# Retention's input projection by fifteen block products in ten chunks by head, one weight sum of each made by GpSimd

## The chip, the core and the metric

The kernel runs on one core of a Trainium2 chip. The metric is the time of one execution in microseconds of device time; the time before is the median of three runs.

## What is computed

Two layers of a backbone over 384 tokens (128 of context, 256 latent ones, three tiles of 128) with a width of 1024. Layer 0 mixes by convolution and attention, layer 1 by retention, and each is followed by a mixture of 16 experts. The change touches the input projection of layer 1 and the retention that uses it:

```python
def mix_retention(h, rope, states, in_w, decay_fwd, decay_bwd, out_w):
    q, k, v, g_f, g_b = jnp.split(h @ in_w, SPLIT1, axis=-1)
...
    y_f, s_f = retention_chunkwise(q, k, v, log_gamma_f, s0_f)   # 8 heads, 128 keys, 256 values each
    y_b, s_b = retention_chunkwise(jnp.flip(q, 2), jnp.flip(k, 2), jnp.flip(v, 2), log_gamma_b, s0_b)
...
    mixed = jax.nn.silu(g_f) * head_rms(y_f) + jax.nn.silu(g_b) * head_rms(y_b)
    return mixed @ out_w, (s_f, s_b)
```

The widths of q, k, v and the two gates are 1024, 1024, 2048, 2048 and 2048. All of it is float32.

## The kernel before

The kernel is one program in which every engine's instructions are written out by hand, with semaphores between them. hT holds the normalised activations, transposed: eight blocks of 128 of the width by 384 tokens. The projection of layer 1 has 16 steps of 512 columns (`q0`, `q1`, `k0`, `k1`, `v0` to `v3`, `f0` to `f3`, `b0` to `b3`, the last two being the gates of the two directions, two heads of values in each step). `q0` is made plainly, for each token tile eight products of 128x128 by 128x512. In the other 15 steps tile 0 is made plainly (L668), and tiles 1 and 2 together by the scheme of Strassen and Winograd: seven products instead of eight, each four times 128x128 by 128x256 (L1117). A float32 product appears as two instructions in the trace, so a product of this kind has eight. For it VectorE makes four sums of weights per step (`term`, L2283) and adds up the products, which ScalarE has copied in part (L1576, L1578), by L2289 to L2304.

The list `RET`, made by `plan_retention`, sets the order of TensorE's work: `job` is one tile of a step, `turn` transposes q and k, and for each head `A` makes the scores and the states, `B` the outputs by value and state, `C` the transposes of the mixed head; `out` and `half` are the output projection (L1098), four inputs of two heads with six products each. ScalarE and VectorE walk the same list in its order, VectorE with the `C` events moved ahead. In a `C` VectorE takes the reciprocal of the root (L2377), multiplies by the gates (L2382) and adds the two directions (L2386, `mix_ready`); TensorE waits for that. In a `B` ScalarE squares the outputs (L1646) and takes the root, for which it loads a table (L1650). GpSimd scales the keys of a head (L1738, `kd_ready`). Each product of the projection and each `out` takes one of three banks of the accumulators in turn, and waits until the use three before has been read (`bank_free`).

SyncE loads the weights: slots of 2 MB, of which the projection uses 3 and 0 in turn, slot 1 for the weight sums and slot 2 for sums of hT and copied products. Behind the retention's weights, in the same queue, come the first ten loads of layer 1's experts; each waits until its slot is free (`kept`, `released`), and the last of them, for `gate_row`, until the output projection is added to x.

Of the kernel before, what the change touches and what calls it, by code (L numbers as in the profile page):

```python
# [10 lines left out]
ALU = mybir.AluOpType  # L11
# [62 lines left out]
STEP_CHUNK = {"q": 0, "k": 2, "v": 4, "f": 8, "b": 12}  # L74


def plan_retention():


    def jobs(*steps):  # L80
        return [("job", s, t) for s in steps for t in range(TT)]

    def outs(j, a, b):
        return [("out", j, i) for i in range(a, b)]

# [12 lines left out]
    e += [("C", 6, 0)] + [("half", 3, i) for i in range(3)] + [("C", 7, 0)] + outs(3, 0, 6)
    return e
# [32 lines left out]
TERMS, SUMS = 1, 2  # L132
HALF = 256

# [14 lines left out]
def plan_stream():  # L149
# [19 lines left out]
    for kind, step, _ in RET:  # L169
        key = ("in", 1, step) if kind == "job" else ("out", 1, step) if kind == "out" else None  # L170
# [9 lines left out]
USES = [sum(PLACE[j] == PLACE[i] for j in range(i)) for i in range(len(STREAM))]  # L180
# [7 lines left out]
for _kind, _s, _t in RET:  # L188
    if _kind == "job":
        JOBS[(1, _s, _t)] = len(JOBS) + 1  # L190
# [50 lines left out]
PLAIN = ("q0",)  # L241
STEPS1 = [st for kind, st, t in RET if kind == "job" and t == 0 and st not in PLAIN]
PAIR_NO = {st: n for n, st in enumerate(STEPS1)}


def bank_uses(ev):

    kind, st, t = ev
    if kind == "job" and st in PAIR_NO and t:
        return [("prod", st, 0), ("prod", st, 1)] if t == 1 else [("prod", st, 2)]  # L250
    return [ev] if kind in ("job", "out") else []


JOB_EVENTS = [e for e in RET if e[0] == "job"]
OUT_EVENTS = [e for e in RET if e[0] == "out"]
SHARED = [use for e in RET for use in bank_uses(e)]
ROPES = [e for e in JOB_EVENTS if e[1][0] in "qk" and e[2] > 0]
UNTIL = {e: n for n, e in enumerate(SHARED)}
COPIED = [e for e in JOB_EVENTS if e[2] == 0 or e[1] in PLAIN or (e[1][0] in "fb" and e[2] == 2)]
COPY_NO = {e: n + 1 for n, e in enumerate(COPIED)}  # L260
OUT_NO = {e: n + 1 for n, e in enumerate(OUT_EVENTS)}
ROPE_NO = {e: n + 1 for n, e in enumerate(ROPES)}
ROPED = {e: sum(r in RET[:RET.index(e)] for r in ROPES) for e in OUT_EVENTS}
LAST_JOB = JOBS[(1,) + JOB_EVENTS[-1][1:]]


def backbone_kernel(nc, x_in, cst, par, fgain, cache_k, cache_v, st_in, mod_w, in_w, out_w, w_gate,
# [3 lines left out]
    with ExitStack() as ctx:  # L271
# [103 lines left out]
        sg1, v1 = [s45(2, TT, 512)], [s45(TT, 512)]  # L375
        k1T, q1T = s45(4, NT), s45(4, NT)
        s6, s7 = cutter((slot(6), SLOT)), cutter((slot(7), SLOT))
        term = slot(TERMS).rearrange("p (a k n) -> p a k n", a=4, k=4)
        hsum = slot(SUMS)[:, 0:4 * 512].rearrange("p (a k n) -> p a k n", a=4, k=4)
        products = slot(SUMS)[:, 4 * 512:5 * 512]  # L380
# [2122 lines left out]
```

## Time and profile before

| | us |
|---|---|
| median of 3 runs (lowest, highest) | 1314.14 (1313.4, 1319.27) |
| the profiled execution: time | 1314.11 |
| the profiled execution: span from the first to the last instruction | 1312.2 |
| TensorE busy in the span | 1226.2 (93%) |
| VectorE busy | 509.8 (39%) |
| ScalarE busy | 291.2 (22%) |
| GpSimd busy | 134.9 (10%) |

The rows below are from that one profiled execution. Times are us from the start of the span, and a group of rows says which view it is. In the timelines a row is a run of like instructions on one engine: its start, how long it lasted, the engine, the line, the operation, what it writes and reads, the shape and the number; at the end in brackets how long the engine had been idle and what released it. PE is TensorE, DVE VectorE, ACT ScalarE, POOL GpSimd, SP SyncE. PEclk is the granted clock of TensorE, where 1.00 is 2.4 GHz and 0.50 is 1.2 GHz.

### The profile page before, as it was taken

Reading aid. Unit: us, or ns where it says so; the run is one execution under the profiler, and the core shown is the slowest. Engines: PE = TensorE matmul, PEld = TensorE weight load, DVE = VectorE, ACT = ScalarE, POOL = GpSimd, SP = SyncE. Lnnn points to the kernel's source line nnn. Section 1 sums busy time; section 2 is a strip of 40 time slices with the busy share of each in tenths; the row PEclk is TensorE's granted clock in tenths of the full one; section 3 lists DMA queues with packets and bytes.
Section 4 is the critical chain, followed back from the end, with each engine's and each line's share of the span. In section 5 each row is a group of like instructions: output and inputs, shape, how many; then the busy total and the mean of one; then the engine's idle time right before and its main releaser. Section 6 shows DMA issues by size and latency. Waiting matters only on the chain. (4 is left out here: it accounts for less than half of the span.)

```text
span 1312.2 us, 14335 instructions
## 1 busy us (share of the span) xinstructions
PE 1226.2 (93%) x5590; PEld 664.3 (51%) x5590; DVE 509.8 (39%) x1010; ACT 291.2 (22%) x700; POOL 134.9 (10%) x145
## 2 busy tenths in 40 slices
PE   7999989998999987989999999999999989999786
PEld 3543446445344423345777756766776453444232
DVE  1375575143000002644525546545565560000044
ACT  2122244132111111124112212311222241111112
POOL 0079800000000010001101000001000000000100
PEclk9999999998999999999999999999999999999998
DMA  9859995485999995732413223231234959999995
GB/s 384 352 204 390 392 424 234 192 346 205 427 427 427 427 427 222 297 130 80 155 70 111 106 81 112 97 136 73 80 145 170 413 202 425 427 426 428 427 424 207
DMA packets 37170, 351.09 MB, mean 268 GB/s; under 512 B 4128, under 2 KB 9568, under 8 KB 17248
## 3 DMA queue, kind: packets, MB, share of 16 engines
q1 hardware_dynamic: 23760, 315.89, 58.6%
q0 software_dynamic: 5472, 20.97, 4.0%
q10 hardware_dynamic: 7856, 13.14, 2.7%
q8 instruction: 50, 0.82, 0.3%
q14 instruction: 32, 0.26, 0.1%
HBM read 331.35 MB, written 18.64 MB: 267 GB/s over the span
## 5 line engine op out<-in xcount | busy, mean ns | idle before, releaser
L668 PE MATMUL PS<-ring,hT 128*128 128x512 f32 x432 | 190.4, 594 | 0.8 <-ACT hT L1280 0.8
L899 PE MATMUL PS<-ring,hT 128*64 128x512 f32 x720 | 163.5, 604 | 20.1 <-DMA ring<-moe_w_up 14.8
L668 PEld LDWEIGHTS PS<-ring,hT 128*128 128x128 f32 x432 | 81.0, 190 | 99.1 <-issue 98.3
L899 PEld LDWEIGHTS PS<-ring,hT 128*64 128x64 f32 x720 | 51.9, 139 | 128.8 <-issue 99.0
L1117 PE MATMUL PS<-ring 128*128 128x256 f32 x480 | 108.7, 379 | 1.2 <-ACT ring L1576 1.2
L2130 DVE TENSOR_TENSOR area<-area,PS 128x512 f32<-128x512 f32 x16 | 11.0, 687 | 234.3 <-PE PS L899 234.3
L919 PE MATMUL PS<-ring,area 128*64 128x512 f32 x400 | 91.4, 605 | 7.8 <-DMA ring<-moe_w_down 6.2
L1117 PEld LDWEIGHTS PS<-ring 128*128 128x128 f32 x480 | 91.1, 190 | 13.9 <-issue 1.6
L1098 PE MATMUL PS<-ring,area 128*128 128x512 f32 x192 | 83.8, 593 | 3.8 <-ACT area L1661 3.8
L1117 PE MATMUL PS<-ring,hT 128*128 128x256 f32 x360 | 82.6, 379 | 0.0
L1117 PEld LDWEIGHTS PS<-ring,hT 128*128 128x128 f32 x360 | 68.2, 190 | 13.4 <-issue 4.8
L2283 DVE TENSOR_TENSOR ring<-ring 128x1024 f32<-128x1024 f32 x60 | 71.0, 1224 | 0.5
L1865 DVE SCALAR_TENSOR_TENSOR area<-area,V 128x414 f32<-128x414 f32 x90 | 66.9, 785 | 0.2
L899 PE MATMUL PS<-area,hT 128*64 128x512 f32 x256 | 61.1, 593 | 2.7 <-DMA area<-moe_w_up 1.4
L1098 PEld LDWEIGHTS PS<-ring,area 128*128 128x128 f32 x192 | 36.2, 190 | 47.2 <-issue 45.8
L919 PEld LDWEIGHTS PS<-ring,area 128*64 128x64 f32 x400 | 28.1, 138 | 60.1 <-issue 48.6
L1738 POOL TENSOR_SCALAR area<-area 128x128 f32<-128x128 f32 x32 | 19.8, 618 | 337.5 <-DVE area L1850 162.6
L1432 ACT ACTIVATE hT<-PS 128x512 f32<-128x512 f32 x32 | 19.1, 596 | 142.4 <-PE PS L934 74.8
L934 PE MATMUL PS<-area 128*128 128x128 f32 x384 | 48.7, 287 | 2.0 <-DVE area L2009 2.0
L934 PEld LDWEIGHTS PS<-area 128*128 128x128 f32 x384 | 46.8, 202 | 7.0 <-issue 7.0
L1686 POOL TENSOR_SCALAR area<-area,V 128x414 f32<-128x414 f32 x30 | 46.0, 1535 | 0.0
L668 PE MATMUL PS<-hT,ring 128*128 128x384 f32 x128 | 42.0, 488 | 0.6 <-DVE hT L1833 0.6
(311 smaller groups left out, 1437.0 us busy)
## 6 DMA issues: line engine op xcount, KB each, us to landing
ring<-moe_w_down SPq DMA_DIRECT2D x25, 2048.0 KB, 25.1
ring<-mod_w SPq DMA_DIRECT2D x24, 2048.0 KB, 11.7
ring<-moe_w_gate SPq DMA_DIRECT2D x23, 2048.0 KB, 22.3
ring<-moe_w_up SPq DMA_DIRECT2D x22, 2048.0 KB, 24.2
ring<-in_w SPq DMA_DIRECT2D x20, 2048.0 KB, 7.6
area<-moe_w_up SPq DMA_DIRECT2D x8, 2048.0 KB, 20.8
ring<-out_w SPq DMA_DIRECT2D x7, 2048.0 KB, 9.1
area<-moe_w_down SPq DMA_DIRECT2D x7, 2048.0 KB, 30.6
```

The source lines that it names most:

```text
L668: mm = pe.matmul(out, lhs(k), rhs(k), start=k == 0, stop=k == KD - 1)
L899: mm = pe.matmul(PS[64 * e:64 * e + 64, j, :], gT[:, 4 * half + k, 64 * e:64 * e + 64], w[e][k], start=half == 0 and k == 0, stop=half == ...
L919: mm = pe.matmul(PS[64 * e:64 * e + 64, 5 + half, :], hidT[:, 2 * part + k, 64 * e:64 * e + 64], w[e][k][:, half * 512:half * 512 + 512], ...
L934: mm = pe.matmul(PS[:, 2 + half, i * P:(i + 1) * P], h[:, t, k * P:(k + 1) * P], pick[:, t, :], start=t == 0, stop=t == TT - 1)
L1098: mm = pe.matmul(PS[:, UNTIL[("out", j, part)] % 3, :], mixT[:, k, cols(t)], wslot(i)[:, k, half * 512:half * 512 + 512], start=k == 0, st ...
L1117: mm = pe.matmul(PS[:, n % 3, j * HALF:(j + 1) * HALF], lhs(k), rhs(k), start=k == 0, stop=k == 3)
L1432: act.activation(gT[:, 4 * half:4 * half + 4, :].rearrange("p a b -> p (a b)"), PS[:, 2 + half, :], ACT.Copy).then_inc(gath_copied, 1)
L1686: pool.tensor_scalar(ctap[:, j % 2, :], apad[:, 3, j:j + CVN], V[:, w + j:w + j + 1], None, ALU.mult).then_inc(pool_chain, 1)
L1738: w = pool.tensor_scalar(kd[:, i, :], ktok[:, t, o:o + P], dec[:, 1, d * RH + a:d * RH + a + 1], DK ** -0.5, ALU.mult, ALU.mult)
L1865: i = dve.scalar_tensor_tensor(cv[:, b, :], apad[:, b, j:j + CVN], V[:, o:o + 1], cv[:, b, :], ALU.mult, ALU.add)
L2130: dve.tensor_tensor(hid, sgate, PS[:, 1, :], ALU.mult).then_inc(hid_ready, 1)
L2283: dve.tensor_tensor(term[:, j], u, v, ALU.subtract).then_inc(term_ready, 1)
```

## The change

All but `q0` of the projection is now made for the three token tiles at once: a matrix of three by two blocks of activations times one of two by three blocks of weights, by 15 products instead of 18. A block of weights is 512 by 256, a chunk three such columns (768), and there are ten chunks, arranged by head: the values and the two gates of a head, or halves of q and k. Every product has the shape that the seven had. For it VectorE makes 11 sums of hT once (`x_sum`, 128x512 each), and for each chunk ten sums of weights (128x1024); an eleventh, w00 + w01 for the last product, is made by GpSimd, between its keys. ScalarE copies 14 times out of the accumulators, and VectorE makes 19 additions (two of them of 128x512, the others of 128x256).

A chunk is eight `part` events, of two products each (the last has one), each with one bank. The heads' events are put at new places between the parts. VectorE's list has also `ahead`, the first five weight sums of the next chunk (four and one), and `end`, the last addition; ScalarE's has the `B` events one step later and a `silu` event, over both gates of a head, some steps behind its chunk. A chunk is 3 MB: two in slot 0 or 3, the third in one half of slot 2; the sums of hT lie in slots 4 and 5, the copied products beside them, q and v in the spare slot.

The core of the diff (new lines; the old ones that they replace are left out where they are the functions printed above):

```diff
+CHUNKS = ((("k", 0), ("k", 1), ("v", 0)), (("f", 0), ("b", 0), ("v", 1)), (("f", 1), ("b", 1), ("v", 2)),
+          (("f", 2), ("b", 2), ("v", 3)), (("f", 3), ("b", 3), ("q", 2)), (("q", 3), ("k", 2), ("k", 3)),
+          *((("v", a), ("f", a), ("b", a)) for a in range(4, RH)))
...
+PRODUCTS = (
+    ((0, 0), ("w", 0, 2)), ((0, 1), ("w", 1, 2)), ("A3", ("w", 0, 0)), ("A6", ("w", 1, 1)),
+    ((2, 1), ("term", 0)), ("A12", ("term", 2)), ("A13", ("w", 1, 0)), ("A2", ("term", 3)),
+    ((1, 0), ("term", 0)), ("A10", ("term", 2)), ("A5", ("w", 1, 1)), ("A15", ("term", 1)),
+    ("A8", ("w", 1, 2)), ("A9", ("w", 0, 2)), ("A1", ("w", 0, 1)))
+TERMS_BY = {4: 2, 5: 3, 6: 4, 7: 5, 8: 7, 9: 8, 10: 9, 11: 1, 12: 10, 13: 6}
+NPROD, NTERM, NCOPY, NADD, NUSE = 15, 10, 14, 19, 8
...
+    e = [("job", "q0", t) for t in range(TT)] + part(0, 0, 3) + [("gate", 0, 0)] + part(0, 3)
+    e += part(1, 0, 4) + [("turn", 0, 0)] + part(1, 4, 6) + [("A", 0, 0)] + part(1, 6)
+    for c in (2, 3):
+        e += part(c, 0, 1) + [("B", c - 2, 0)] + part(c, 1, 5) + [("C", c - 2, 0), ("A", c - 1, 0)] + part(c, 5)
+    e += outs(0, 0, 2) + [("B", 2, 0)] + outs(0, 2, 5) + [("A", 3, 0)] + outs(0, 5, 6) + [("C", 2, 0)]
+    e += part(4, 0, 1) + [("B", 3, 0)] + part(4, 1)
+    e += part(5, 0, 4) + [("C", 3, 0)] + part(5, 4)
+    e += part(6, 0, 4) + [("turn", 1, 0)] + part(6, 4)
+    e += outs(1, 0, 2) + [("A", 4, 0)] + outs(1, 2, 4) + [("B", 4, 0)] + outs(1, 4, 6)
+    e += part(7, 0, 1) + [("C", 4, 0)] + part(7, 1)
+    e += part(8, 0, 1) + [("A", 5, 0)] + part(8, 1, 4) + [("B", 5, 0)] + part(8, 4)
+    e += part(9, 0, 1) + [("C", 5, 0), ("A", 6, 0)] + part(9, 1, 4) + [("B", 6, 0)] + part(9, 4)
+    e += [("A", 7, 0)] + outs(2, 0, 3) + [("B", 7, 0)] + outs(2, 3, 6)
     e += [("C", 6, 0)] + [("half", 3, i) for i in range(3)] + [("C", 7, 0)] + outs(3, 0, 6)
...
+def plan_vector():
+    order = list(RET)
+    for a, ev in enumerate((("part", 2, 4), ("part", 3, 4), ("out", 0, 5), ("part", 5, 3), ("part", 7, 0), ("part", 9, 0),
+                            ("out", 2, 0))):
+        moved(order, ("C", a, 0), ev)
+    for c in range(NCHUNK):
+        order.insert(order.index(("part", c, NUSE - 1)) + 1, ("end", c, 0))
+        if c:
+            before = RET[RET.index(("part", c, 0)) - 1]
+            if before == ("part", c - 1, NUSE - 1):
+                order.insert(order.index(("part", c - 1, NUSE - 2)) + 1, ("ahead", c, 0))
+                order.insert(order.index(("part", c - 1, NUSE - 1)) + 1, ("ahead", c, 1))
+            else:
+                j = max(e[1] for e in RET[:RET.index(("part", c, 0))] if e[0] == "out")
+                order.insert(order.index(("out", j, 4)) + 1, ("ahead", c, 0))
+                order.insert(order.index(("out", j, 5)) + 1, ("ahead", c, 1))
+    return order
...
+def plan_scalar():
...
+    for a in range(RH):
+        after = next(e for e in RET[RET.index(("B", a, 0)):] if e in steps)
+        order.remove(("B", a, 0))
+        order.insert(order.index(after) + 1, ("B", a, 0))
+        c = MADE_IN[("b", a)]
+        after = steps[steps.index(("part", c, NUSE - 1)) + 2]
+        order.insert(order.index(after) + 1, ("silu", a, 0))
...
+                elif l == 1 and k in (SHARE, 4):
+                    sp.wait_ge(prod_mm, NPROD * NCHUNK)
...
+            def product(c, m):
...
+                if m in TERMS_BY:
+                    pe.wait_ge(term_ready, NTERM * c + TERMS_BY[m])
+                if m == NPROD - 1:
+                    pe.wait_ge(pool_chain, 2 * TAPS - 2 + c + 1)
                 for k in range(4):
+                    mm = pe.matmul(product_of(c, m), lhs[:, k, :], rhs[:, k, :], start=k == 0, stop=k == 3)
...
+            def copy_products(c, piece):
...
+                if piece == 0:
+                    for kind, n in CHUNKS[c]:
+                        if kind == "q":
+                            act.wait_ge(turn_mm, 2 * TT)
+                        elif kind == "k":
+                            need(act, kd_ready, 4 * (n // 2))
+                        elif kind == "v":
+                            need(act, rB_mm, TT * (n - 1))
+                        else:
+                            need(act, mix_ready, n - 1)
+                    act.wait_ge(prod_mm, NPROD * c + 2)
...
...
+            for kind, c, b in RET:
+                if kind == "part" and b == 3:
+                    w00, w01 = w_part(c, 0, 0), w_part(c, 0, 1)
+                    pool.wait_ge(term_ready, NTERM * c + 7)
+                    pool.tensor_tensor(w01, w00, w01, ALU.add).then_inc(pool_chain, 1)
+                elif kind == "turn" or (kind == "A" and c % 4 < 3):
+                    keys_decayed(next(keys))
...
+            def terms(c, piece):
...
+                if piece == 1:
+                    dve.wait_ge(prod_mm, NPROD * c + 1)
+                    dve.wait_ge(term_ready, NTERM * c + 5)
+                    w_add(w02, w01, w02, ALU.add)
+                elif piece == 3:
+                    dve.wait_ge(prod_mm, NPROD * c + 6)
+                    w_add(term[:, 0], w01, w11, ALU.subtract)
+                    dve.wait_ge(term_ready, NTERM * c + 6)
+                    w_add(term[:, 2], w02, w11, ALU.subtract)
+                elif piece == 4:
+                    dve.wait_ge(term_ready, NTERM * c + 8)
+                    w_add(w11, w00, w11, ALU.add)
+                    w_add(w12, term[:, 2], w12, ALU.subtract)
...
+            def add_products(c, piece):
...
+                elif piece == 2:
+                    dve.wait_ge(prod_copied, NCOPY * c + 11)
+                    onto(y[2][:, 2, :], copied[0], ALU.add, 1)
+                    onto(y[0][:, 1:3, :], copied[0].unsqueeze(1).to_broadcast([P, 2, HALF]), ALU.subtract, 2)
+                    onto(y[2][:, 2, :], copied[1], ALU.add, 4)
+                    onto(y[0][:, 0, :], copied[1], ALU.add, 2)
...
+            for ev in VECTOR:
+                kind, a, b = ev
+                if kind == "part":
+                    if b:
+                        terms(a, b)
+                        add_products(a, b - 1)
+                elif kind == "ahead":
+                    terms_ahead(a, b)
+                elif kind == "end":
+                    add_products(a, NUSE - 1)
```

## Rows read from the trace of the kernel before

**Rows 1.** Busy us (instructions) by stage; then PEclk, DMA share, GB/s.

```profile
612.00:1051.80 439.80, 433.21 (x1642) 299.47 (x1641) 234.78 (x394) 95.44 (x227) 19.79 (x32) 1.00 0.36 135
...
1204.00:1312.00 108.00, 81.00 (x334) 27.27 (x330) 31.65 (x40) 16.71 (x28) 5.63 (x6) 0.95 0.86 360
```

**Rows 2.** SyncE's timeline of DMA issues: the last load ahead of the experts.

```profile
1053.81 0.47 SPq L554 DMA_DIRECT2D area<-moe_w_gate  x1
```

**Rows 3.** TensorE's timeline: the first product of layer 1's experts.

```profile
1073.39 0.64 PE L899 MATMUL PS<-gate_row,hT 128*64 128x512 f32 x1
```

**Rows 4.** DMA issues of the page: count, KB each, median us to landing.

```profile
ring<-in_w SPq DMA_DIRECT2D x20, 2048.0 KB, 7.6
```

**Rows 5.** TensorE's timeline: one step of 512 columns, and what follows it.

```profile
839.24 7.03 PE L668 MATMUL PS<-ring,hT 128*128 128x512 f32 x16
846.10 3.62 PE L1117 MATMUL PS<-ring,hT 128*128 128x256 f32 x16
...
858.19 0.82 PE L1219 MATMUL PS<-C,area 128*128 128x128 f32 x6
```

**Rows 6.** TensorE's timeline: its two longest waits in retention.

```profile
756.86 1.96 PE L1117 MATMUL PS<-ring 128*128 128x256 f32 x8 [1.23 <-ACT ring L1576]
...
768.97 20.84 PE L1098 MATMUL PS<-ring,area 128*128 128x512 f32 x48 [1.91 <-ACT area L1661]
```

**Rows 7.** VectorE's timeline: four weight sums and a C.

```profile
840.70 4.75 DVE L2283 TENSOR_TENSOR ring<-ring 128x1024 f32<-128x1024 f32 x4
845.37 0.18 DVE L2377 RECIPROCAL stat<-stat 128x6 f32<-128x6 f32 x1
...
848.08 0.96 DVE L2386 TENSOR_TENSOR area<-area 128x768 f32<-128x768 f32 x1
```

**Rows 8.** VectorE's groups by shape: line, operation, shape, count | busy us, mean ns | idle before.

```profile
L2330 DVE TENSOR_TENSOR area<-PS,gate_row 128x512 f32<-128x512 f32 x24 | 16.6, 691 | 41.3 <-PE PS L1098 41.1
...
L2351 DVE TENSOR_TENSOR area<-PS,area 128x384 f32<-128x384 f32 x16 | 8.1, 549 | 11.4 <-PE PS L1183 11.4
...
L2357 DVE SCALAR_TENSOR_TENSOR area<-area,PS 128x256 f32<-128x256 f32 x16 | 7.0, 476 | 3.0 <-PE PS L1190 2.8
...
L2294 DVE TENSOR_TENSOR area<-area,ring 128x256 f32<-128x256 f32 x9 | 3.8, 422 | 16.2 <-ACT area L1578 16.2
```

**Rows 9.** TensorE's timeline: an A (to the next row), three output products (likewise).

```profile
723.96 0.83 PE L1183 MATMUL PS<-ring 128*128 128x128 f32 x6
...
726.36 3.62 PE L1117 MATMUL PS<-ring,hT 128*128 128x256 f32 x16
...
1002.63 10.46 PE L1098 MATMUL PS<-ring,area 128*128 128x512 f32 x24
1012.93 1.89 PE L1204 MATMUL PS<-area 128*128 128x256 f32 x8
```

**Rows 10.** ScalarE's groups by shape, of retention: the squares, a silu.

```profile
L1646 ACT ACTIVATE area<-area 128x256 f32<-128x256 f32 x45 | 18.1, 403 | 73.8 <-DVE area L2373 73.8
...
L1607 ACT ACTIVATE ring<-ring 128x1024 f32<-128x1024 f32 x4 | 4.2, 1058 | 18.6 <-DVE ring L2304 18.5
```

**Rows 11.** ScalarE's timeline: the table load ahead of the root.

```profile
754.64 1.28 ACT L1650 ACT_TABLE_LOAD   x1
```

**Rows 12.** Two lines of layer 0's convolution: duration ns, least, median, most.

```profile
L1865 DVE SCALAR_TENSOR_TENSOR area<-area,V x90: 620/644/1451, 57.7 to 220.7; 128x414 f32<-128x414 f32 x90
...
L1689 POOL TENSOR_TENSOR area<-area x30: 914/1058/1593, 75.9 to 153.7; 128x414 f32<-128x414 f32 x30
```

**Rows 13.** Busy us by stage, as rows 1: a stretch behind an idle time.

```profile
481.60:485.00 3.40, 3.08 (x8) 0.99 (x10) 0.00 (x0) 0.00 (x0) 2.77 (x3) 0.50 1.02 434
```

**Rows 14.** TensorE's timeline: the work behind three idle times.

```profile
481.92 8.89 PE L899 MATMUL PS<-ring,hT 128*64 128x512 f32 x32 [2.80 <-DMA ring<-moe_w_up]
...
499.50 3.65 PE L919 MATMUL PS<-ring,area 128*64 128x512 f32 x16 [2.44 <-DMA ring<-moe_w_down]
...
1258.49 5.35 PE L919 MATMUL PS<-ring,area 128*64 128x512 f32 x16 [2.42 <-DMA ring<-moe_w_down]
```

More of the change, by code:

```diff
@@ L169, in plan_stream @@
     for kind, step, _ in RET:
-        key = ("in", 1, step) if kind == "job" else ("out", 1, step) if kind == "out" else None
+        key = ("in", 1, step) if kind in ("job", "part") else ("out", 1, step) if kind == "out" else None
         if key and key not in seen:
@@ L179 @@
 INDEX = {key: i for i, key in enumerate(STREAM)}
-USES = [sum(PLACE[j] == PLACE[i] for j in range(i)) for i in range(len(STREAM))]
+IS_CHUNK = [kind == "in" and l == 1 and c != "q0" for kind, l, c in STREAM]
+LOADED = [sum(32 if PLACE[j] in (APART, ONCE) or IS_CHUNK[j] else 16 for j in range(i + 1) if PLACE[j] == PLACE[i])
+          for i in range(len(STREAM))]
 BEFORE = [max([j for j in range(i) if PLACE[j] == PLACE[i]], default=None) for i in range(len(STREAM))]
@@ L187 @@
         JOBS[(0, _c, _t)] = len(JOBS) + 1
-for _kind, _s, _t in RET:
-    if _kind == "job":
-        JOBS[(1, _s, _t)] = len(JOBS) + 1
+for _t in range(TT):
+    JOBS[(1, "q0", _t)] = len(JOBS) + 1
 JOBS0 = 2 * CB + 3 * TT
@@ L262, with moved @@
 ROPE_NO = {e: n + 1 for n, e in enumerate(ROPES)}
-ROPED = {e: sum(r in RET[:RET.index(e)] for r in ROPES) for e in OUT_EVENTS}
-LAST_JOB = JOBS[(1,) + JOB_EVENTS[-1][1:]]
-def backbone_kernel(nc, x_in, cst, par, fgain, cache_k, cache_v, st_in, mod_w, in_w, out_w, w_gate,
+TURNED_IN = (MADE_IN[("k", 1)], MADE_IN[("k", 3)])
+def moved(order, ev, before):
+    order.remove(ev)
+    order.insert(order.index(before), ev)
+def plan_vector():
[15 more added lines that the diff above has]
+    return order
@@ new lines, in plan_scalar @@
+def plan_scalar():
+    order = list(RET)
+    steps = [e for e in RET if e[0] in ("part", "out")]
+    for a in range(RH):
[5 more added lines that the diff above has]
+        order.insert(order.index(after) + 1, ("silu", a, 0))
+    return order
+VECTOR, SCALAR = plan_vector(), plan_scalar()
@@ L1740, in _ @@
                 w.then_inc(kd_ready, 1)
+            keys = iter(range(RH))
+            for kind, c, b in RET:
[5 more added lines that the diff above has]
+                    keys_decayed(next(keys))
             experts(1)
@@ L2306, in _, with w_add @@
[L2306 to L2322 removed]
+            def w_add(dst, a, b, op):
+                dve.tensor_tensor(dst, a, b, op).then_inc(term_ready, 1)
@@ L2492 @@
     args.append([given(f"mod_w{l}", mods[l]) for l in range(2)])
-    for n, rows, columns in (("in_w", D, 512), ("out_w", 512, D)):
-        args.append([given(f"{n}{l}", slots(a[f"{n}{l}"], rows, columns)) for l in range(2)])
+    w = a["in_w1"]
+    args.append([given("in_w0", slots(a["in_w0"], D, 512)), given("in_w1", slots(w[:, 0:512], D, 512))])
+    parts = [[w[:, COLUMNS[kind] + HALF * n:COLUMNS[kind] + HALF * (n + 1)] for kind, n in chunk] for chunk in CHUNKS]
+    parts = _np.stack([_np.stack(p) for p in parts]).reshape(NCHUNK, 3, 2, 4, P, HALF)
+    args.append(given("in_c1", parts.transpose(0, 4, 2, 1, 3, 5).reshape(NCHUNK, P, 6 * BLOCK)))
+    args.append([given(f"out_w{l}", slots(a[f"out_w{l}"], 512, D)) for l in range(2)])
     for n, rows, columns in (("moe_w_gate", D, FF), ("moe_w_up", D, FF), ("moe_w_down", FF, D)):
```

397 lines of the change are left out of this document (205 added, 192 removed).

## The prediction

> **What bounds the kernel now.** I read the busy times by stage first, then TensorE's timeline through retention, VectorE's and ScalarE's beside it, and last the rows of GpSimd and of the granted clock. In the stretch of retention, 612.0 to 1051.8, TensorE is busy 433.2 of 439.8 us and VectorE 234.8 [rows 1]: TensorE sets the pace, and its waits are short. In the last stage it is busy 81.0 of 108.0 us [rows 1], since the expert weights arrive too slowly there. So a gain in retention must get past that stage. It does: the last of the ten early weight transfers is issued at 1053.8 [rows 2], behind the last output product, and the experts start at 1073.4 [rows 3]. In the changed order the slot that `out 2` holds is free only after its products, 24 us before retention's end, and five transfers stand behind it; with 7.6 us from issue to landing of 2 MB [rows 4] even one after the other takes 38 us, against 24 + 21.6 up to the experts' start. All later transfers follow slots that TensorE frees. I let the whole tail move with retention's end, one to one.
>
> **Removed and added on TensorE.** A step of 512 columns now runs from 839.24 to 858.19: tile 0 takes 6.86 (839.24 to 846.10), and the 7 products of tiles 1 and 2 take 12.09, that is 1.727 each [rows 5]. 15 steps: 15 x 18.95 = 284.2. After it each chunk of 768 columns is 15 products of the same shape: 15 x 1.727 = 25.9, and ten of them 259.1. TensorE does **25.2 us** less. Scores, states, outputs and turns stay the same in number. Two waits of the old order go, 1.23 and 1.91 [rows 6]: **-3.1**.
>
> **What VectorE gets.** One weight sum of 128x1024 takes 4.67 / 4 = 1.17 (840.70 to 845.37) [rows 7]; an addition of 128x256 0.42, of 128x512 0.69 [rows 8]. Before: 15 x (4.67 + 4 x 0.42 + 2 x 0.69) = 116. After: per chunk 10 sums and 19 additions, two of them wide: 11.7 + 17 x 0.42 + 1.38 = 20.2 of the 25.9, ten times 202. With 234.8 + 86 = 321 of some 440 us VectorE doesn't become the bound in the sum. But it works strictly in its own order, and there I look at each place where TensorE waits for it. The seven more sums of hT (7 x 0.69) lie beside q0's tiles of 6.86 each: nothing, and 2 if that cover is gone.
>
> **The waits at C.** C of a head (reciprocal, six products with the gate, one addition) takes VectorE 845.37 to 849.04 = 3.67 [rows 7], and TensorE's transposes wait for it. I follow each chain from a TensorE event, with 0.2 for the handover.
> C2: from the end of `out 0,4`: two passes of the output addition 1.38 [rows 8], then the four sums ahead for chunk 4, 4.67, then A3's mask and state products 2 x 0.55 + 2 x 0.48 = 2.05 [rows 8], then C 3.67: 12.0. TensorE has only A3 (723.96 to 726.36 = 2.40) and one output product (10.30 / 3 = 3.43) in between [rows 9]: it waits 6.1.
> C4: from the end of `out 1,4`: 1.38 + 4.67 + 1.38 + 1.17 + 3.67 + 0.2 = 12.5, against 3.43 + 3.45: 5.6.
> C5: from the end of product 11 of chunk 8. ScalarE's copies are in line behind the six squares of B5, 6 x 0.40 [rows 10], a table load of 1.28 [rows 11] and the root, 4.0 in all, so that product 10 is copied 1.8 late; additions 1.26, sums 4.67, additions 0.84, the fifth sum 1.17, one addition 0.42, C 3.67: 13.8, against five products, 8.6: 5.2, and I take 5.0.
> C0 and C1: from B's end. ScalarE copies products 2 and 3 (until about 5), loads the table and makes the silu of 1536 columns (1.28 and 1.5 times 1.06 [rows 10]), then squares and root 4.0, then copies products 4 and 5 (until 12.5); VectorE adds 1.95 and makes C: about 18, against eight products, 13.8: 4.2 each. That ScalarE's squares and root hold up a copy for which TensorE waits is seen already: the 1.23 [rows 6].
> C3 has no sums in its chain; the same count leaves about 1.
> Together **+26**. All these durations are measured ones of the same shapes; pipelining could take some tenths off each, and a sum misplaced by me one or two whole waits. Bounds: +15 to +32.
>
> **GpSimd's sum.** It waits for VectorE's seventh sum of the chunk and must be done before product 14, 12 us later; GpSimd's next keys stand behind it. Its price lies elsewhere. In the convolution of layer 0, VectorE's two-input pass of 414 columns takes 0.62 at the least and 1.45 at the most, where GpSimd's addition of 414 takes 0.91 to 1.59 [rows 12]: VectorE seems to be held for nearly a whole GpSimd addition. By width that is 0.83 x 1024 / 414 = 2.0 a chunk, right behind the eighth sum. In a chunk without heads VectorE is then at 10.4 + 0.2 + 2.3 + 2.0 + 1.95 + 1.17 = 18.0 when product 10 wants its weights at 17.3. So 0.7 in the chunks without a head there, about 3 in chunk 5, where C3 stands in it as well, nothing where ScalarE is late anyway (chunks 2, 3): **+5**. Bounds: 0, if VectorE is not held, to 10, if GpSimd's four key scalings, kept behind the sum, also make the first A late.
> The Trainium skill (SBUF — State Buffer, "Who interferes with whom") says that a VectorE instruction with two SBUF inputs and a GpSimd one that reads SBUF exclude each other, and that the later one blocks fully until the other is done. By that rule the hold is the whole addition, the trace's 0.83 of 0.91 agrees, and it speaks against giving GpSimd this sum inside VectorE's busiest piece; the sum above stands on the row alone.
>
> **The clock.** After an idle time of 2.80 the granted clock of 481.6 to 485.0 is 0.50, that is 1.2 GHz [rows 13], and 32 products take 8.89 instead of twice 3.45; after 2.42 sixteen take 5.35; after 2.44 at 499.5 they take 3.65, with no loss [rows 14]. So such a gap costs 0 to 1.8. Five waits of 4 us and more lie ahead; retention has none of them now and holds 2.4 GHz throughout [rows 1]. A part of a slow stretch falls into the longer gap itself; I take 1.1 each: **+5.5**, bounds 0 and 9.
>
> **Sum.** -25.2 - 3.1 + 26 + 5 + 5.5 = +8.2. The profiled execution has a span of 1312.2 and a time of 1314.1, equal to the median of the runs; 1314.1 + 8.2 = 1322. Bounds taken together: -13 to +23, 1301 to 1337. Loads cost nothing: a chunk's weights are asked for when the chunk two before is through (four and seven: before six outputs), 20 us ahead of their first sum, against 7.6 for 2 MB [rows 4] and half as much again. If that cover were gone, it would cost some 5 in each chunk.
>
> **Rivals.** (1) The gain comes through in part: the chains at C are half as late as I count (ScalarE's copies go earlier, sums overlap), so that the waits stay near 2 us and the clock at 2.4 GHz: -25.2 - 3.1 + 13 + 2 = -13, 1301. For it: TensorE waits at most 1.9 in retention now. Against it: C2 and C4 are plain lines on one engine. (2) The waits are there, but the clock doesn't fall and VectorE isn't held: 1314.1 - 2.3 = 1312. For it: the gap of 2.44 without loss. Against: these gaps are twice as long. (3) GpSimd's sum becomes the bound: if VectorE's stream keeps it out until more than 12.4 us have gone, product 14 waits in each chunk; at 15 us that is 2.6 x 10 more, 1348. Against it: GpSimd's longest addition of 414, 1.59, is 3.9 by width. (4) VectorE loses a little at each of the 29 additions and sums of a chunk for waits that I don't see: 0.05 each lengthens every chain by about 1, and with more lost at products 10: 1330.
>
> **How the numbers follow.** Forecast 0.45, rival 1 0.15, rival 2 0.20, rival 3 0.08, rival 4 0.12. Within 0.5% (1307.5 to 1320.7, about what a measurement of this kernel tells from no change) lie rival 2 and a third of the forecast's own spread: 0.35. Faster: rival 1, 0.15. Slower: two thirds of the forecast, rivals 3 and 4: 0.50. The range leaves out the far half of rival 1 and rival 3: 1304 to 1336. The forecast's own range is 1314 to 1330.
>
> **What would show it.** TensorE's waits released by the one wide addition of C, 4 to 6 us at five heads; granted clock 0.50 for a few us behind them; the ten chunks at 25.9 each where no head stands in them, up to 0.7 more at product 10; VectorE's first addition behind the eighth sum at 2 us more. A kernel with none of the waits at C makes the forecast wrong on the fast side, waits for GpSimd at product 14 on the slow side.

## The result, and the profile after

| | before | after |
|---|---|---|
| median of five runs, us (lowest, highest) | 1314.14 (1313.40, 1319.27) | 1327.11 (1325.48, 1328.62) |
| ratio, with its 95% interval | | 1.010 (1.0086 to 1.0113) |
| span of the profiled execution | 1312.2 | 1324.5 |
| retention, from the end of `q0` to the last output product | 439.8 | 452.6 |
| from there to the first expert product | 21.6 | 23.6 |
| from there to the end of the span | 238.8 | 238.3 |

The change makes the kernel 1% slower, 13 us. Retention is 12.8 longer and the routing behind it 2.0; what comes before retention was 2.0 shorter in this execution (609.98 in place of 612.0), and that differs from run to run of one kernel (617.18 in another profile of the same kernel, below). So kernels are compared here by their medians and by the length of retention. Three of the executions below, one of the full fill and two of the kernel before, had a mean clock of 0.65 to 0.85 and are left out of the medians.

The busy times by stretch (columns as in [rows 1]) of the kernel after: retention, the routing behind it, and three stretches in which the clock was low.

```profile
609.98:1062.60 452.62, 422.69 (x1761) 331.96 (x1760) 325.27 (x542) 118.19 (x322) 63.89 (x45) 0.97 0.33 127
...
1062.60:1086.20 23.60, 19.22 (x133) 16.06 (x131) 15.19 (x56) 11.80 (x27) 1.72 (x3) 0.78 0.69 285
...
692.50:699.30 6.80, 6.09 (x21) 5.38 (x22) 4.59 (x7) 1.53 (x4) 0.00 (x0) 0.50 0.12 40
777.80:784.60 6.80, 4.75 (x15) 4.04 (x16) 4.47 (x7) 0.94 (x3) 0.00 (x0) 0.50 0.88 364
1067.90:1078.10 10.20, 8.82 (x45) 6.02 (x44) 4.05 (x21) 4.94 (x12) 1.18 (x2) 0.50 0.80 332
```

The first row answers to the first of [rows 1]. TensorE has less work, and yet is busy for 422.7 of retention where 433.2 less the forecast 25.2 would be 408; and it is idle for 29.9 where it was idle for 6.6. The granted clock was 1.00 in all of that stage and is 0.97. In retention there are six stretches at 0.50: at C0, C1, C2, product 10 of chunk 5, C4 and C5 (from 692.5, 733.4, 777.8, 835.8, 910.9 and 979.2). The next rows show the waits there.

TensorE's timeline of the kernel after: the start of two chunks, the waits, the first expert product.

```profile
609.98 3.62 PE L1212 MATMUL PS<-ring,hT 128*128 128x256 f32 x16
...
635.93 3.62 PE L1212 MATMUL PS<-ring,hT 128*128 128x256 f32 x16
...
693.21 1.54 PE L1297 MATMUL PS<-C,area 128*128 128x128 f32 x6 [3.62 <-DVE area L2550]
733.27 1.43 PE L1297 MATMUL PS<-C,area 128*128 128x128 f32 x6 [3.61 <-DVE area L2550]
779.85 1.54 PE L1297 MATMUL PS<-C,area 128*128 128x128 f32 x6 [5.70 <-DVE area L2550]
805.18 8.87 PE L1212 MATMUL PS<-ring 128*128 128x256 f32 x40 [0.54 <-ACT ring L1644]
828.65 0.88 PE L1297 MATMUL PS<-C,area 128*128 128x128 f32 x6 [0.78 <-DVE area L2550]
829.87 1.97 PE L1212 MATMUL PS<-ring,hT 128*128 128x256 f32 x8 [0.35 <-DVE ring L2386]
835.91 10.52 PE L1212 MATMUL PS<-ring 128*128 128x256 f32 x40 [2.34 <-DVE ring L2386]
912.18 1.54 PE L1297 MATMUL PS<-C,area 128*128 128x128 f32 x6 [5.46 <-DVE area L2550]
930.13 8.87 PE L1212 MATMUL PS<-ring 128*128 128x256 f32 x40 [0.54 <-ACT ring L1644]
979.38 1.54 PE L1297 MATMUL PS<-C,area 128*128 128x128 f32 x6 [4.25 <-DVE area L2550]
...
1086.21 0.64 PE L981 MATMUL PS<-gate_row,hT 128*64 128x512 f32 x1
```

A chunk without a head takes 25.95 (609.98 to 635.93), as counted from [rows 5]. The six waits at C come to 3.62 + 3.61 + 5.70 + 0.78 + 5.46 + 4.25 = 23.4, four at or near product 10 (0.54, 0.35, 2.34, 0.54) to 3.8; both waits of [rows 6] are gone. The reader can see the clock in the durations: the transposes of a C take 0.88 at full clock and 1.54 behind a long wait, and a row of forty instructions takes 8.87 at 805.18 and 10.52 at 835.91. The last row answers to [rows 3].

VectorE's timeline of the kernel after: the chain that ends in C2, and the eighth weight sum of chunk 5 with the addition behind it.

```profile
768.41 0.69 DVE L2494 TENSOR_TENSOR area<-PS,gate_row 128x512 f32<-128x512 f32 x1 [2.02 <-PE PS L1180]
...
769.86 4.63 DVE L2386 TENSOR_TENSOR ring<-ring 128x1024 f32<-128x1024 f32 x4
774.41 1.01 DVE L2515 TENSOR_TENSOR area<-PS,area 128x384 f32<-128x384 f32 x2
...
776.33 2.46 DVE L2546 SCALAR_TENSOR_TENSOR area<-area,stat 128x256 f32<-128x256 f32 x6
778.83 0.96 DVE L2550 TENSOR_TENSOR area<-area 128x768 f32<-128x768 f32 x1
...
828.51 2.35 DVE L2386 TENSOR_TENSOR ring<-ring 128x1024 f32<-128x1024 f32 x2
830.78 2.57 DVE L2428 TENSOR_TENSOR area<-area,ring 128x256 f32<-128x256 f32 x1
...
833.88 0.41 DVE L2428 TENSOR_TENSOR area<-area,ring 128x256 f32<-128x256 f32 x1
```

From the end of `out 0,4` (768.41) to the end of C2 (779.79) pass 11.4 us, of which 4.63 are the early sums of chunk 4; the prediction counted 12.0. The first addition behind the eighth sum takes 2.57, others of its shape 0.41 to 0.42: VectorE is held for 2.15. So it is in six of the ten chunks; in chunks 2 and 3 it waits for ScalarE meanwhile, and in chunks 0 and 6 GpSimd is the one that waits, while VectorE's next instructions have their usual length. GpSimd's sum, the line L1835 of the kernel after with its least, median and greatest duration in ns:

```profile
L1835 POOL TENSOR_TENSOR ring<-ring x10: 3256/3264/7147, 623.3 to 992.4; 128x1024 f32<-128x1024 f32 x10
```

### The profile page after: what moved, and what is told of

Read it like the earlier page. It is cut to its first block and busy times, and to the rows that moved or that the text cites. A ratio compares the mean times of both kernels' runs of the same rounds, so it can differ in the third digit from the quotient of the medians.

```text
span 1324.5 us, 14911 instructions
## 1 busy us (share of the span) xinstructions
PE 1217.4 (92%) x5710; PEld 697.8 (53%) x5710; DVE 606.8 (46%) x1157; ACT 314.0 (24%) x795; POOL 182.1 (14%) x155
## 5 line engine op out<-in xcount | busy, mean ns | idle before, releaser
L1212 PE MATMUL PS<-ring 128*128 128x256 f32 x880 | 200.0, 385 | 3.4 <-DVE ring L2386 2.3
L1212 PEld LDWEIGHTS PS<-ring 128*128 128x128 f32 x880 | 169.6, 193 | 28.7 <-issue 3.3
L2386 DVE TENSOR_TENSOR ring<-ring 128x1024 f32<-128x1024 f32 x100 | 119.6, 1237 | 11.7 <-PE PS L1212 10.5
L750 PE MATMUL PS<-ring,hT 128*128 128x512 f32 x192 | 85.1, 597 | 0.8 <-ACT hT L1358 0.8
L1212 PE MATMUL PS<-ring,hT 128*128 128x256 f32 x320 | 75.8, 386 | 0.3 <-DVE ring L2386 0.3
L1835 POOL TENSOR_TENSOR ring<-ring 128x1024 f32<-128x1024 f32 x10 | 40.3, 4034 | 229.7 <-DVE ring L2386 229.7
L1212 PEld LDWEIGHTS PS<-ring,hT 128*128 128x128 f32 x320 | 61.8, 194 | 10.0 <-issue 1.5
L750 PEld LDWEIGHTS PS<-ring,hT 128*128 128x128 f32 x192 | 35.7, 190 | 47.8 <-issue 47.5
L1644 ACT ACTIVATE area<-PS 128x256 f32<-128x256 f32 x70 | 23.7, 389 | 127.7 <-PE PS L1212 90.2
L2106 DVE TENSOR_TENSOR area<-area,C 128x384 f32<-128x384 f32 x20 | 10.8, 557 | 81.2 <-DVEq L2331 77.3
## 6 DMA issues: line engine op xcount, KB each, us to landing
ring<-mod_w SPq DMA_DIRECT2D x24, 2048.0 KB, 11.7
ring<-moe_w_up SPq DMA_DIRECT2D x22, 2048.0 KB, 24.4
```

Of the source, the lines that this page charges most:

```text
L750: mm = pe.matmul(out, lhs(k), rhs(k), start=k == 0, stop=k == KD - 1)
L1212: mm = pe.matmul(product_of(c, m), lhs[:, k, :], rhs[:, k, :], start=k == 0, stop=k == 3)
L1644: act.activation(dst, product_of(c, m), ACT.Copy, scale=scale).then_inc(prod_copied, 1)
L1835: pool.tensor_tensor(w01, w00, w01, ALU.add).then_inc(pool_chain, 1)
L2386: dve.tensor_tensor(dst, a, b, op).then_inc(term_ready, 1)
```

## The experiments

The theory: the change does what it says on TensorE, and loses it to three things, each with its own cause: C events that stand behind work which isn't needed yet, in VectorE's order and in ScalarE's; GpSimd's sum, which holds VectorE inside its busiest piece; and, larger than I had put it, the low clock that TensorE gets behind the waits that these make. Each run stands against the kernel before on the same chip (medians of that 1313.1 to 1315.7, so that 2 or 3 us between two of these runs say little where retention doesn't differ as well).

| run | median, us | ratio to before (95% interval) | retention, us | TensorE's PEclk in it |
|---|---|---|---|---|
| full fill | 1313.59 | 0.9998 (0.9974 to 1.0022) | 439.70 | 1.00 |
| part fill | 1316.96 | 1.0025 (1.0010 to 1.0040) | 443.06 | 0.99 |
| VectorE's order | 1302.74 | 0.9905 (0.9870 to 0.9941) | 427.28 | 0.99 |
| late GpSimd sum | 1320.68 | 1.0045 (1.0028 to 1.0063) | 444.74 | 0.97 |
| half GpSimd sum | 1323.30 | 1.0063 (1.0040 to 1.0086) | 447.90 | 0.97 |
| VectorE makes the sum | 1319.63 | 1.0033 (1.0012 to 1.0054) | 445.83 | 0.97 |
| late sum and first heads | 1309.00 | 0.9953 (0.9930 to 0.9976) | 434.47 | 0.98 |
| both orders, late sum | 1286.06 | 0.9777 (0.9735 to 0.9819) | 412.17 | 1.00 |
| both orders, VectorE's sum | 1284.75 | 0.9797 (0.9769 to 0.9826) | 412.16 | 1.00 |
| the changed kernel again | 1326.21 | 1.0101 (1.0083 to 1.0119) | 451.40 | 0.97 |

**1. Full fill: the clock by itself.** TensorE makes thrown-away products where it waited; nothing is ready any earlier.

```diff
+FILL = {0: 5, 1: 5, 2: 8, 4: 8, 5: 6}
...
                 elif kind == "C":
+                    if a in FILL:
+                        pe.wait_ge(yr_ready, TT * a + 1)
+                        keep_busy(6, FILL[a], hT[:, 0, :])
                     pe.wait_ge(mix_ready, a + 1)
```

> Five of the six waits at C (C0 3.62, C1 3.61, C2 5.70, C4 5.46, C5 4.25) are filled with thrown-away products of 384 columns (5, 5, 8, 8 and 6 of them, some 0.65 us each) in a bank that has been read by then; nothing that is computed changes, and C is ready no earlier. Theory (the slow clock behind these waits costs some 11 us in all, twice what I had put down): no stretch at 0.50 behind these five places, work behind them at full pace, 1327 - 11 = 1316 (1313 to 1318). Rival (the slow stretches lie mostly in time that is idle anyway and the rest of the loss is elsewhere): 1326 to 1328. Rival of the prediction's own size (1.1 for each gap): 1327 - 5.5 = 1321.5.

The median is 1313.59, 13.5 under the changed kernel, by extra work alone. Busy times of retention, and of the routing behind it, of the kernel with the full fill:

```profile
608.43:1048.13 439.70, 430.40 (x1825) 333.57 (x1824) 325.12 (x542) 118.18 (x322) 63.18 (x45) 1.00 0.34 131
...
1048.14:1069.73 21.59, 15.20 (x133) 13.36 (x131) 15.20 (x56) 11.48 (x27) 1.72 (x3) 1.00 0.75 312
```

Its timeline of TensorE:

```profile
691.61 0.87 PE L1301 MATMUL PS<-C,area 128*128 128x128 f32 x6 [0.39 <-DVE area L2554]
...
773.64 0.88 PE L1301 MATMUL PS<-C,area 128*128 128x128 f32 x6 [0.55 <-DVE area L2554]
...
827.36 8.87 PE L1213 MATMUL PS<-ring 128*128 128x256 f32 x40 [2.34 <-DVE ring L2390]
```

Retention is 12.9 shorter and at 2.4 GHz throughout; the transposes take 0.87 again. The routing, where nothing was changed, is back at 21.6: the 2.0 that the changed kernel lost there were clock as well. So the low clock cost 12.9 + 2.0 in the profiles and 13.5 by the medians. The two rivals with 0 and 5.5 fall.

**2. Part fill: what a shorter gap costs.** The same with fewer products (2, 2, 5, 5 and 3).

> The same thrown-away products as in the full fill, but fewer (2, 2, 5, 5 and 3), so that of each of the five waits some 2.2 to 2.5 us of idle time is left, about the gap from which the prediction took its price. Theory (what the clock costs depends on how long TensorE is idle before: gaps of 2.3 cost little, those of 3.6 and more cost 2 to 3 each): at most two short stretches at 0.50 in retention, 2 us of lost work at most, 1314 to 1318. Rival (each gap of that length costs as much as the long ones, 13 in all): 1325 to 1328, stretches at 0.50 behind all five. Rival (the prediction's 1.1 for each gap holds at this length): 1319 to 1321.

The median is 1316.96, 3.4 above the full fill; retention is 443.06, 3.4 above as well. TensorE's timeline of the kernel with the part fill, at C0, C1, C2 and C4:

```profile
693.08 1.17 PE L1301 MATMUL PS<-C,area 128*128 128x128 f32 x6 [2.33 <-DVE area L2554]
731.85 0.88 PE L1301 MATMUL PS<-C,area 128*128 128x128 f32 x6 [2.33 <-DVE area L2554]
776.78 0.87 PE L1301 MATMUL PS<-C,area 128*128 128x128 f32 x6 [2.48 <-DVE area L2554]
...
905.13 1.54 PE L1301 MATMUL PS<-C,area 128*128 128x128 f32 x6 [2.24 <-DVE area L2554]
```

Only two of the six gaps (these four, 2.30 at C5 and 2.34 at product 10 of chunk 5), C0 and C4, are followed by slow work (1.17 and 1.54 in place of 0.88), and not the longest of them: 3.4 / 6 = 0.6 a gap. Gaps of this length, near the 2.42 and 2.44 of [rows 14], cost less than the 1.1 that I took; the five of 3.6 to 5.7 cost 2.3 on average, 1.6 to 3.0 each (half of TensorE's busy time in each stretch at 0.50). The routing takes 23.2 here, so a part of its slow clock is back too.

**3. VectorE's order at C2, C4 and C5.** C ahead of the early weight sums.

```diff
+    moved(order, ("C", 2, 0), ("A", 3, 0))
+    moved(order, ("C", 4, 0), ("out", 1, 5))
+    moved(order, ("C", 5, 0), ("part", 8, 7))
...
+    for c, ev in ((4, ("ahead", 4, 1)), (7, ("ahead", 7, 1))):
+        moved(order, ("ahead", c, 0), ev)
+    for n in range(2):
+        moved(order, ("ahead", 9, n), ("part", 9, 0))
```

> Only VectorE's order is changed at three heads: C2 stands ahead of A3, the sixth output addition and the five early weight sums of chunk 4; C4 ahead of the sixth output addition and the early sums of chunk 7; C5 ahead of the last pieces of chunk 8 and the early sums of chunk 9. Theory (the waits at C2, C4 and C5 are VectorE's own line: early weight sums that are not needed yet stand ahead of C): 5.7 + 5.5 + 4.25 go but for about 1, and half the slow-clock stretches behind them, some 6.5 more: 1327 - 21 = 1306 (1302 to 1311). Rival (the waits only move: the early sums, now late, make product 4 of chunks 4, 7 and 9 or the next A wait as long): 1324 to 1329, with new waits of 3 us and more at those places.

1302.74, 24.4 under the changed kernel, more than the 21 expected. Retention is 25.3 shorter. Of that 3.7 can't be put down to this edit: the slow work at C0 and at product 10 of chunk 5 (3.0 and 1.6) is missing too, with the waits there as they were, and C1's stretch is 6.8 long in place of 3.4, which costs 1.0 more. The rest, 21.6, is near the 21 expected. Its timeline of TensorE has no wait at C2, C4 and C5; what is left, besides 2.34 in chunk 5, is

```profile
699.38 0.87 PE L1304 MATMUL PS<-C,area 128*128 128x128 f32 x6 [3.62 <-DVE area L2557]
736.49 1.54 PE L1304 MATMUL PS<-C,area 128*128 128x128 f32 x6 [3.62 <-DVE area L2557]
...
916.99 8.87 PE L1219 MATMUL PS<-ring 128*128 128x256 f32 x40 [1.55 <-DVE ring L2393]
```

The rival had a grain of truth: the wait at product 10 of chunk 7 grows from 0.54 to 1.55, since the sums now come later there.

**4. The late GpSimd sum.** One number: it waits for VectorE's tenth sum.

```diff
-                    pool.wait_ge(term_ready, NTERM * c + 7)
+                    pool.wait_ge(term_ready, NTERM * c + 10)
```

> GpSimd's weight sum waits for VectorE's tenth sum of the chunk instead of the seventh. Theory (the sum holds VectorE for 2.15 us, and does so where product 10 waits for the sums behind it): the waits at product 10 (2.34, 0.54, 0.54, 0.35) go, and the slow stretch behind the longest; the hold itself is seen again behind the tenth sum, where nothing waits for it: 1327 - 4.5 = 1322.5 (1321 to 1325). Rival (the hold costs as much in the new place, by a later C or by GpSimd being late for product 14): 1326 to 1330, with waits for GpSimd at product 14.

1320.68, 6.4 under the changed kernel (4.5 expected, so just under the range; in the profiled execution 7.9 of retention). The waits at product 10 are down to 0.18, and no product waits for GpSimd. The 0.35 in chunk 5, at product 8, was expected to go and stays: it isn't GpSimd's. The slow stretch at C0 is missing too, for which this edit gives no reason; see the end. VectorE's and GpSimd's timelines of this kernel, just behind the tenth sum of chunk 2:

```profile
694.42 1.22 DVE L2386 TENSOR_TENSOR ring<-ring 128x1024 f32<-128x1024 f32 x1
695.55 0.41 DVE L2428 TENSOR_TENSOR area<-area,PS 128x256 f32<-128x256 f32 x1
695.88 0.41 DVE L2428 TENSOR_TENSOR spare_slot<-spare_slot,PS 128x256 f32<-128x256 f32 x1
696.22 1.01 DVE L2515 TENSOR_TENSOR area<-PS,area 128x384 f32<-128x384 f32 x2
697.15 0.86 DVE L2521 SCALAR_TENSOR_TENSOR area<-area,PS 128x256 f32<-128x256 f32 x2
```

```profile
695.72 2.37 POOL L1835 TENSOR_TENSOR ring<-ring 128x1024 f32<-128x1024 f32 x1 [29.38 <-DVE ring L2386]
```

While GpSimd's sum runs (695.72 to 698.09) VectorE does six instructions with one operand from the accumulators (PS), all in their usual time. And the sum itself takes 2.37 here, against 3.26 where it had first to wait for VectorE. The hold is not gone everywhere. In chunk 5 additions follow that read no accumulator, and four of them take 3.41, against 1.69 without GpSimd in run 6; but no product waits behind them:

```profile
833.29 3.41 DVE L2428 TENSOR_TENSOR area<-area,ring 128x256 f32<-128x256 f32 x4
```

**5. Half of the sum.** GpSimd adds 512 of the 1024 columns; the other half of the weight stays unsummed.

```diff
-                    pool.tensor_tensor(w01, w00, w01, ALU.add)
+                    pool.tensor_tensor(w01[:, 0:2], w00[:, 0:2], w01[:, 0:2], ALU.add)
```

> GpSimd's weight sum is made over the first half of its columns only (512 of 1024), so product 14 uses a weight of which half is not summed; all else is the same. Theory (VectorE is held for as long as GpSimd's addition lasts): the sum takes some 1.6 to 1.8, and VectorE's first addition behind the eighth weight sum is held for 1.0 to 1.2 in place of 2.15; the wait at product 10 of chunk 5 falls from 2.34 to about 1.2; 1327 - 3 = 1324 (1322 to 1326). Rival (the 2.15 are a fixed price of a handover between the two engines): 2.0 to 2.2 again, 1327.

1323.30, 3.8 under the changed kernel. VectorE's first addition behind the eighth sum, TensorE's product 10 of chunk 5, and GpSimd's line, each from its view of this kernel:

```profile
829.61 1.49 DVE L2428 TENSOR_TENSOR area<-area,ring 128x256 f32<-128x256 f32 x1
```

```profile
833.65 8.87 PE L1212 MATMUL PS<-ring 128*128 128x256 f32 x40 [1.26 <-DVE ring L2386]
```

```profile
L1835 POOL TENSOR_TENSOR ring<-ring x10: 2176/2180/6063, 623.4 to 987.9; 128x512 f32<-128x512 f32 x10
```

The hold is 1.49 - 0.41 = 1.08, half of 2.15, and the wait at product 10 falls by as much, 2.34 to 1.26. The price goes with the width; a fixed price of a handover is ruled out. (The sum's own 2.18 was expected at 1.6 to 1.8: it holds the same 0.9 of waiting for VectorE as the 3.26.)

**6. VectorE makes the sum.**

```diff
                     w_add(w12, term[:, 2], w12, ALU.subtract)
+                elif piece == 5:
+                    w_add(w01, w00, w01, ALU.add)
```

> GpSimd makes no weight sum; VectorE makes it as its eleventh of the chunk, behind the additions that follow the ninth and tenth; else the changed kernel. Theory (given to GpSimd the sum holds VectorE for 2.15, made by VectorE itself it takes 1.17, and in a place where no product waits for what is behind it): the waits at product 10 go as with the late sum, no addition of 2.6 is left, C5 comes up to 1.2 later; 1322 (1319 to 1325). Rival (VectorE is the scarce engine, so that 1.17 more in each chunk delays every C): 1328 to 1335.

1319.63, as with the late sum (1320.68). C5 waits 4.32, not 1.2 more: ScalarE's copies are late there in any case, and VectorE is idle for 1.14 before an addition that needs one of them. For VectorE its own 1.17 are cheaper than the 2.15 for which the help holds it: its busy time in retention is 322.3, against 325.3 in the changed kernel. Against the late sum (320.8) it saves nothing.

**7. The first two heads.** With the late sum, and for heads 0 and 1 only: ScalarE makes the silu right behind its chunk and the squares at their place in `RET`, VectorE makes C between the sums and the additions of a piece.

```diff
-        order.remove(("B", a, 0))
-        order.insert(order.index(after) + 1, ("B", a, 0))
+        if a > 1:
+            order.remove(("B", a, 0))
+            order.insert(order.index(after) + 1, ("B", a, 0))
...
-        after = steps[steps.index(("part", c, NUSE - 1)) + 2]
+        after = steps[steps.index(("part", c, NUSE - 1)) + (0 if a < 2 else 2)]
...
+    for a in range(2):
+        i = order.index(("part", a + 2, 3))
+        order.remove(("C", a, 0))
+        order[i:i + 1] = [("terms", a + 2, 3), ("C", a, 0), ("adds", a + 2, 2)]
```

> GpSimd's sum behind the tenth weight sum as before this run, and for heads 0 and 1 alone: ScalarE makes the silu right behind its chunk, and the squares before it copies products 2 and 3; VectorE makes C0 and C1 between the seventh and eighth weight sum and the four additions behind them. Theory (the waits at C0 and C1 are a chain of silu, squares, copies and additions, of which the silu and the additions needn't stand ahead of C): C0 and C1 wait 1.2 in place of 3.6, no slow clock behind them, product 10 of these chunks waits 0.5 at most; against the run with the late sum alone (1320.7): -4 from the waits and -3 from the clock, 1314 (1310 to 1317). Rival (the additions put behind C make products 10 to 13 of chunks 2 and 3 wait for their sums or banks as long): 1319 to 1322.

1309.00, 11.7 under the late sum alone and 1 under the range: there is no wait at C0 and C1 at all, where I had left 1.2 each. No other product waits for the additions put behind C. ScalarE's order and VectorE's were changed together here, so what each of them gives isn't known.

**8. All together.**

> VectorE's order at C2, C4 and C5, the order of ScalarE and VectorE at C0 and C1, and GpSimd's late sum, all together. Theory (each wait has its own cause and the waits and the clock behind them are all that the change lost): no wait above 1.5 in the ten chunks, granted clock 1.00 all through retention, retention some 414 in place of 452.6, 1291 (1287 to 1296), 23 less than the kernel before the change, near the 28 that TensorE's lesser work and the old waits promise. Rival (what is gained in retention is lost in the last stage, where expert weights arrive too slowly): retention as short, but the experts start no earlier than 1060 or wait longer, 1298 to 1303.

1286.06: 28 under the kernel before, 41 under the changed one, and 1 under the range. Busy times of retention and routing, and TensorE's longest waits in the chunks:

```profile
611.32:1023.49 412.17, 408.10 (x1762) 322.14 (x1761) 320.37 (x542) 117.96 (x322) 45.99 (x45) 1.00 0.36 140
...
1023.49:1045.08 21.59, 15.20 (x134) 13.38 (x132) 15.20 (x56) 11.49 (x27) 1.72 (x3) 1.00 0.75 310
1045.08:1283.40 238.32, 212.42 (x1025) 85.05 (x1024) 43.24 (x75) 35.50 (x60) 10.08 (x11) 0.97 0.91 384
```

```profile
808.67 0.88 PE L1309 MATMUL PS<-C,area 128*128 128x128 f32 x6 [0.78 <-DVE area L2566]
809.89 1.97 PE L1224 MATMUL PS<-ring,hT 128*128 128x256 f32 x8 [0.35 <-DVE ring L2398]
813.77 8.87 PE L1224 MATMUL PS<-ring 128*128 128x256 f32 x40 [0.19 <-DVE ring L2398]
```

TensorE is busy for 408.1 in retention, 25.1 less than before. The last stage is as long as ever (238.3), though it now starts 28 us earlier: the rival that put the loss there falls.

**9. All together, the sum on VectorE.**

> All the new orders as in the kernel with both orders (1286.1), but the weight sum that GpSimd makes is VectorE's eleventh. Theory (the late sum of GpSimd holds VectorE where nothing waits): no difference, 1286 (1284 to 1288). Rival (VectorE, 12 us busier and no longer held for 2.15 a chunk, makes some C earlier or later): 1280 to 1283 or 1289 to 1292, with a wait at C that is gone or new.

1284.75, and retention 412.16 against 412.17: no difference. Where nothing waits behind it, it doesn't matter which engine makes the sum.

**10. The changed kernel again.**

> The changed kernel itself, for a second profile. Theory (the waits are fixed by the order of the work, but which of them the clock answers, and for how long, differs from execution to execution): the waits at C within 0.1 of 3.62, 3.61, 5.70, 0.78, 5.46, 4.25, and the stretches at 0.50 behind the three longest again, behind C0, C1 and product 10 perhaps not; 1324 to 1329. Rival (the clock's answer is as fixed as the waits): the same six stretches with the same lengths.

1326.21, with the waits at C at 3.62, 3.62, 5.71, 0.78, 5.47 and 4.25. All six slow stretches were there again, which I had not expected of C0, C1 and product 10; only the one at C0 was shorter, 3.4 in place of 6.8, and began behind the transposes:

```profile
700.47 0.87 PE L1297 MATMUL PS<-C,area 128*128 128x128 f32 x6 [3.62 <-DVE area L2550]
739.26 1.44 PE L1297 MATMUL PS<-C,area 128*128 128x128 f32 x6 [3.62 <-DVE area L2550]
```

## Why the prediction was right, and where it was not

The side was right (slower by over 0.5% was given 0.50), and 1327.1 lies in the range and in the forecast's own range, 5 above the forecast. That it came so near is in part luck: three terms were too high, by 4.5 together, and hide about half of the 9.5 by which the clock was too low.

| step | predicted | measured | from |
|---|---|---|---|
| TensorE's work | -25.2 | -25.1 | busy 433.2 before, 408.1 in run 8 |
| old waits gone | -3.1 | -3.8 | [rows 6], and 0.69 at an A of the kernel before (911.52) |
| waits at C | +26 | +23.4 | the six rows after |
| waits near product 10 | +5 | +3.8 | the four rows after; 3.4 of it GpSimd's, run 4 |
| clock, in retention | +5.5 | +12.9 to +13.2 | run 1; half of TensorE's 26.4 busy in the six stretches |
| ends of products ahead of new waits | not counted | about +1.2 | an estimate, below |
| clock, behind retention | 0 | +2.0 | routing 23.6, 21.6 in runs 1 and 8 |

By busy and idle time the account closes: -25.1 of work, +14.6 of busy time for the same work (422.7 against 408.1 in run 8), and 29.9 - 6.6 = +23.3 of idle time make the +12.8 of retention. Of the 14.6 the slow stretches explain 13.2. For most of the other 1.4 there is an estimate: the row of products at 609.98 lasts 3.62, yet the next starts 3.45 later, at 613.43. So 0.17 of a row's end is hidden where products follow at once and counted where a wait follows, and with seven more waits than in run 8 that makes 1.2.

**The step that failed is the clock.** "I take 1.1 each: +5.5, bounds 0 and 9." It measured 12.9 to 13.2 in retention, outside these bounds. The mechanism was right, the size not: the price came from rows behind gaps of 2.4 to 2.8, and the same sentence knew that the gaps ahead were longer. Run 2 shows that at the length of those rows it would even have been too high (0.6 a gap), run 1 and the stretches that at 3.6 to 5.7 it is 2.3 on average. That a part of a stretch falls into the gap was so (2.0 at C2, from 777.80 to 779.85), but the stretches at C0, C2 and C4 were 6.8 to 6.9 long where [rows 13] has one of 3.4, and cost 2.4 to 3.0 each; the other three cost 1.6 to 1.7. There were six gaps with slow work behind them, not five: product 10 of chunk 5, with 2.34, made one as well. And "I let the whole tail move with retention's end, one to one" missed that the clock can fall behind retention too, in a stage that was not touched.

**The waits at C** were read from single rows of durations, engine by engine, and hold within 0.6 each for C0 to C4 (3.6, 3.6, 5.7, 0.8, 5.5 against 4.2, 4.2, 6.1, 1, 5.6) and 0.75 for C5 (4.25 against 5.0). Runs 3 and 7 show that they came from the order of the work: with the early sums behind C (at C5 the last pieces of chunk 8 as well), and with the silu, the squares and the additions moved, the waits are gone. Which of the pieces in a chain of several counted how much, they don't show. In C2 the sum was too long at A3's mask and state products, 1.7 from 774.41 in place of 2.05, and by the 0.2 of handover; the other chains I didn't take apart.

**GpSimd's sum** held VectorE for 2.15 where 2.0 was forecast from a row of another width, runs 4 and 5 show the cause and that it goes with the width, and the 2.34 in chunk 5 stands against "about 3". The Trainium skill (SBUF — State Buffer, "Who interferes with whom") says that a VectorE instruction with two inputs from SBUF and a GpSimd instruction that reads SBUF shut each other out, and that VectorE's with at most one such input, outside its two-port modes, don't contend. Both halves agree with the trace: 2.57 for an addition of two SBUF operands, 0.41 to 0.55 for those with an operand from the accumulators beside a running GpSimd sum in run 4.

**The rivals.** Rival 1 (chains half as late) fails on the waits themselves; rival 2 (no clock, no hold) on runs 1, 4 and 5. Rival 3 fails: no product 14 waited for GpSimd, whose sum took 7.1 at the most, against 12 us of cover. What it feared did happen in a small way, as VectorE's stream kept GpSimd out in chunks 0 and 6. Rival 4 is not seen either: weight sums run at the pace of [rows 7], 4.63 for the four at 769.86. Loads cost nothing, as said: no product of retention waits for a DMA.

## What to carry to other kernels

When one engine has less to do, its partners' lines decide what is left of the gain: here all 28 us were there to be had, and an order of VectorE and ScalarE that puts what the bounding engine waits for ahead of what is made early brought them. A gap of TensorE costs its own length and often slow work behind it; price that from gaps of the same length (0.6 on average for gaps near 2.3 here, 2.3 for those of 3.6 to 5.7), expect a single one to differ, and where a gap can't be closed, thrown-away products in it pay, 13 us here. Work given to GpSimd isn't free for VectorE: put it beside instructions that read the accumulators, or leave it on VectorE if it is short.

## What the runs showed of the hardware that I had not expected

The clock's answer to a gap is not a function of the gap alone. The wait at C0 was 3.6 in five kernels; the transposes behind it took 1.54 in the changed kernel and 0.87 in its second profile (with products slowed behind them instead), and in runs 3 and 4 there was no slow stretch at C0 at all, while C1, with the same 3.6, had one of 6.8, twice as long as in the changed kernel. Product 10 of chunk 5 waits 2.34 in the changed kernel, its second profile and runs 1, 2 and 3: its forty instructions take 10.5 in the first two and 8.87 in the other three. With this run 4's gain in retention is accounted for: of the 7.9, 3.2 are idle time and 1.6 the slow work at product 10; of the rest some 2.5 are stretches at the Cs that came out otherwise (3.0 less at C0, 1.0 more at C1, 0.5 less in the other three together).

The routing behind retention starts with the same wait of 2.0 in every profile, and no later one is longer. It had a slow stretch in all eight profiles in which retention had one (routing 23.2 to 25.2) and none in the four in which retention ran at full clock: the kernel before and runs 1, 8 and 9 (21.6). What ties the two together was not tried and stays open.
